# Gated products turned by transposing transfers, attention scores folded from two key blocks into one, and GpSimd's rows issued earlier

**Trace summary.** How to read it: one execution, slowest core, us unless ns; L and a number is a source line. 1 busy time by engine, 2 the same in 40 slices (tenths; PEclk the granted TensorE clock), 3 DMA queues, 4 the chain that set the end, 5 groups by cost and what they waited for, 6 DMA issues and landing times.

```text
span 2307.3 us, 34028 instructions; the slowest of 8 cores (2304.6 to 2307.5 us)
## 1 busy us (share of the span) xinstructions
PE 2240.4 (97%) x12118; PEld 1066.3 (46%) x12118; DVE 1029.4 (45%) x1558; ACT 657.7 (29%) x1126; POOL 576.3 (25%) x630
## 2 busy tenths in 40 slices
PE   6999999999999999999999999999999999999996
PEld 3544445444555444444444444444444444444443
DVE  5558887887997111121232422322312312315535
ACT  5447555766777101101112000000000000002433
POOL 0220000111776111111143122021021121124665
PEclk9999999999999999999999999999999999999998
DMA  9653152433121544344484364444433344364503
GB/s 236 166 92 65 29 92 40 74 56 64 32 54 29 101 77 79 66 81 83 92 205 78 65 118 73 75 80 83 74 73 73 74 78 88 73 110 73 92 10 137
DMA packets 33797, 192.60 MB, mean 83 GB/s; under 512 B 3681, under 2 KB 5089, under 8 KB 13665
## 3 DMA queue, kind: packets, MB, share of 16 engines
q0 software_dynamic: 23360, 154.94, 37.9%
q1 hardware_dynamic: 9554, 34.18, 4.4%
q10 hardware_dynamic: 720, 1.31, 0.2%
HBM read 336.96 MB, written 8.39 MB: 150 GB/s over the span
## 4 chain that ended last, share of the span: by engine, by line
PE 89%; DVE 5%; ACT 2%; issue 2%; POOL 0%; DMA 0%; DVEq 0%; SPq 0%; ACTq 0%; POOLq 0%
PE pb L608 53%; PE pb L616 13%; PE pb L1007 13%; PE pb L795 2%; ACT arena L1134 1%; DVE arena L1421 1%; DVE arena L1548 1%; PE pair L713 1%; PE pb L653 1%; DVE arena L1564 1%; PE pb L1030 1%; DVE arena L1456 1%; PE pb L727 0%; PE pair L717 0%; PE pair L672 0%
## 5 line engine op out<-in xcount | busy, mean ns | idle before, releaser
L608 PE MATMUL pb<-arena 128*128 128x512 bf16 x5632 | 1222.8, 379 | 1.1 <-DVE arena L1554 0.7
L608 PEld LDWEIGHTS pb<-arena 128*128 128x128 bf16 x5632 | 550.8, 98 | 667.0 <-issue 4.6
L616 PE MATMUL pb<-arena 128*128 128x512 bf16 (+1 forms) x1760 | 391.6, 376 | 0.0
L1007 PE MATMUL pb<-arena 128*128 128x512 bf16 x1408 | 305.2, 379 | 0.3 <-DVE arena L1745 0.3
L1342 ACT ACTIVATE arena<-pb 128x512 f32<-128x512 f32 x88 | 52.3, 597 | 781.6 <-DVE pb L1724 781.6
L616 PEld LDWEIGHTS pb<-arena 128*128 128x128 bf16 x1760 | 165.4, 98 | 187.0 <-issue 4.4
L1707 DVE TENSOR_TENSOR arena<-pb,arena 128x512 f32<-128x512 f32 x224 | 154.8, 691 | 217.0 <-PE pb L1007 144.7
L1007 PEld LDWEIGHTS pb<-arena 128*128 128x128 bf16 x1408 | 137.7, 98 | 166.9 <-issue 1.3
L1724 DVE TENSOR_TENSOR pb<-pb,arena 128x512 f32<-128x512 f32 x120 | 83.9, 700 | 284.1 <-PE pb L608 270.0
L1456 DVE SCALAR_TENSOR_TENSOR arena<-arena 128x1024 f32<-128x1024 f32 x132 | 172.5, 1307 | 15.6 <-ACT arena L1118 9.8
L1745 DVE TENSOR_TENSOR arena<-pb,arena 128x512 bf16<-128x512 f32 x88 | 60.9, 692 | 244.7 <-PE pb L608 244.7
(11 more groups left out here) (222 smaller groups left out, 1921.3 us busy)
## 6 DMA issues: line engine op xcount, KB each, us to landing
arena<-w_in POOLq DMA_DIRECT2D x52, 1024.0 KB, 9.9
arena<-w_gate POOLq DMA_DIRECT2D x22, 1024.0 KB, 9.1
arena<-w_up POOLq DMA_DIRECT2D x22, 1024.0 KB, 9.1
arena<-w_down POOLq DMA_DIRECT2D x20, 1024.0 KB, 9.1
arena<-xr SPq DMA_DIRECT2D x8, 1024.0 KB, 12.8
arena<-xpr SPq DMA_DIRECT2D x8, 1024.0 KB, 12.7
arena<-w_ssd_br POOLq DMA_DIRECT2D x8, 1024.0 KB, 9.0
arena<-w_o POOLq DMA_DIRECT2D x8, 1024.0 KB, 13.7
```

The source lines that it names most:

```text
L608: ins = e.matmul(out=bk[:, 0:MW], lhsT=wb[:, k, cb * 128:(cb + 1) * 128], rhs=src[:, k, tg * MW:(tg + 1) * MW], start=(k == 0), stop=(k == ...
L616: ins = e.matmul(out=bk[:, 0:b - a], lhsT=wb[:, k, cb * 128:(cb + 1) * 128], rhs=src[:, k, a:b], start=(k == 0), stop=(k == KC - 1))
L1007: ins = e.matmul(out=bk[:, 0:MW], lhsT=wdn[cp][0][:, k, cb * 128:(cb + 1) * 128], rhs=ACTT[:, ring + k, tg * MW:(tg + 1) * MW], start=(k = ...
```

**Starting point.**

| what | value |
|---|---|
| time, median of 3 (lowest to highest) | 2310.51 us (2309.2 to 2312.06) |
| profiled execution: its time / span of the slowest core | 2309.83 us / 2307.5 us |
| granted TensorE clock, by core | 0.995 to 0.996 of full |
| TensorE busy | 2240.4 us, 97% |
| VectorE busy | 1029.4 us, 45% |
| ScalarE busy | 657.7 us, 29% |
| GpSimd busy | 576.3 us, 25% |

**Computes.**

```python
D_MODEL, BATCH, SEQ, WINDOW, ATTN_BLOCK, CHUNK = 2048, 4, 2048, 128, 128, 128
# branch A: 16 heads of 64, 4 KV heads; 128-query blocks see the block before and their own
scores = jnp.einsum('bnqhgd,bnkhd->bnhgqk', qb, kw) * (HEAD_DIM ** -0.5)   # k over 256 keys
valid = (dist >= 0)[None] & (dist < WINDOW)[None] & (key_pos >= 0)          # 128 of the 256 keys
scores = jnp.where(valid[None, :, None, None], scores, -jnp.inf)
m = jnp.maximum(scores.max(axis=-1), sink)
e = jnp.exp(scores - m[..., None])
probs = e / (e.sum(axis=-1) + jnp.exp(sink - m))[..., None]
out = jnp.einsum('bnhgqk,bnkhd->bnqhgd', probs, vw)
out_a = attn @ w_attn_br[i]
# branch B: conv, SiLU, chunked SSD scan of 32 heads in 4 groups, 128-token chunks
xbc = jax.nn.silu(causal_depthwise_conv(xbc, conv_w[i], conv_b[i])).astype(f32)
y = ssd_chunked(xh, dt, a_neg, bm, cm)
y = (y + d_skip[i].astype(f32)[:, None] * xh).reshape(b, s, D_INNER)
y = rmsnorm(y * jax.nn.silu(z.astype(f32)), g_ssd[i], SSM_NORM_EPS).astype(x.dtype)
out_s = y @ w_ssd_br[i]
merged = jax.nn.sigmoid(g_a) * out_a + jax.nn.sigmoid(g_s) * out_s
h = h + merged @ w_o[i]
h = h + (jax.nn.silu(f @ w_gate[i]) * (f @ w_up[i])) @ w_down[i]
```

**Modification.** The mask is no longer added on TensorE, except for the first query block; the raw scores of the block before are copied over those of the own block wherever the own key lies ahead of the query, and maxima, exponentials and turns then work on one block of 128 keys. Behind the turns GpSimd splits the turned probabilities by the diagonal into the two operands for V with `affine_select`. In the SSD loop the turns by TensorE and the copies by ScalarE are replaced by a transposing transfer on SyncE's queue from `vg`, which has four buffers instead of two. The last turns of attention come one tick later, and GpSimd's `rows_of_a` one tick earlier.

```diff
@@ -231,7 +232,8 @@
         pre = [A.lo_alloc([128, 3 + TK], F32) for _ in range(NB)]
         cacc = [A.lo_alloc([128, TK], F32) for _ in range(NB)]
         ATT0 = A.lo
-        attE = [A.lo_alloc([128, 4, 256], BF16) for _ in range(2)]
+        attE = [A.lo_alloc([128, 4, 128], BF16) for _ in range(2)]
+        att_spare = [A.lo_alloc([128, 512], BF16) for _ in range(2)]
         attP = [A.lo_alloc([128, 8, 128], BF16) for _ in range(2)]
         attO = A.lo_alloc([128, 1024], BF16)
         P1 = A.lo
...
@@ -297,12 +300,13 @@
         A.lo = P2
         Btok_m = [A.lo_alloc([128, 128], BF16) for _ in range(2)]
         cbm = [A.lo_alloc([128, 128], BF16) for _ in range(2)]
+        vg = [A.lo_alloc([128, 512], BF16), vg_end]
         assert A.lo <= P3
         A.lo = P0
         Sd = A.lo_alloc([128, 512], F32)
         grow = [A.lo_alloc([128, 512], F32) for _ in range(2)]
         MT = [A.lo_alloc([128, 4, 128], BF16) for _ in range(2)]
-        vg = [A.lo_alloc([128, 512], BF16) for _ in range(2)]
+        vg += [A.lo_alloc([128, 512], BF16) for _ in range(2)]
         Rq = [dtv_w[:, k * NT * 32:(k + 1) * NT * 32].bitcast(BF16).rearrange("p (h l) -> p h l", h=4) for k in (1, 3, 4, 7)]
         Rq += [A.lo_alloc([128, 4, 128], BF16) for _ in range(NT - 4)]
         xd = [A.lo_alloc([128, 512], BF16) for _ in range(2)]
...
@@ -537,7 +540,7 @@
         assert len(SC_TICK) == 4 * NT
         PT_TICK = {t + 3: n for t, n in SC_TICK.items()}
         PV_TICK = {t + 5: n for t, n in SC_TICK.items()}
-        AT_TICK = {t + 6: n // 4 for t, n in SC_TICK.items() if n % 4 == 3}
+        AT_TICK = {t + 7: n // 4 for t, n in SC_TICK.items() if n % 4 == 3}
 
         LR_TICK = {DTM + 6 + 3 * i: i for i in range(4)}
         RQ_TICK = {DTM + 18 + c: c for c in range(4)}
...
@@ -709,22 +712,22 @@
                     if n == 0:
                         e.wait_ge(s_rope, len(ROPE))
                     bk = claim(prb, ("sc", n), "act")
-                    for hh in range(2):
-                        e.matmul(out=bk[:, hh * 512:(hh + 1) * 512], lhsT=identb, rhs=bc(maskb[0 if j else 1].unsqueeze(1), [128, 2, 256]), start=True, stop=False)
+                    if j == 0:
+                        for hh in range(2):
+                            e.matmul(out=bk[:, hh * 512:(hh + 1) * 512], lhsT=identb, rhs=bc(maskb[1].unsqueeze(1), [128, 2, 256]), start=True, stop=False)
                     for i in range(2):
                         for hh in range(2):
                             hs = slice(hh * 64, (hh + 1) * 64)
                             ins = e.matmul(out=bk[:, hh * 512 + i * 256:hh * 512 + (i + 1) * 256], lhsT=QT[hs, b * 4 + hp * 2 + i, j * 128:(j + 1) * 128],
-                                           rhs=KT[hs, b, j * 128:j * 128 + 256], start=False, stop=(i == 1))
+                                           rhs=KT[hs, b, j * 128:j * 128 + 256], start=(j > 0), stop=(j > 0 or i == 1))
                     ins.then_inc(s_pair, 1)
 
                 def probs_turned(n):
 
                     e.wait_ge(s_ex, n + 1)
                     bk = claim(paux, ("pt", n), "act").bitcast(BF16)
-                    for kb in range(2):
-                        for i in range(4):
-                            ins = e.transpose(out=bk[:, (kb * 4 + i) * 128:(kb * 4 + i + 1) * 128], in_=attE[n % 2][:, i, kb * 128:(kb + 1) * 128], identity=identb)
+                    for i in range(4):
+                        ins = e.transpose(out=bk[:, i * 128:(i + 1) * 128], in_=attE[n % 2][:, i, :], identity=identb)
                     ins.then_inc(s_paux, 1)
 
                 def values(n):
...
@@ -732,7 +735,7 @@
                     j, u = n // 4, n % 4
                     if n == 0:
                         e.wait_ge(s_vone, 1)
-                    e.wait_ge(s_paux_act, paux.freed(("pt", n)))
+                    e.wait_ge(s_pm, 2 * n + 2)
                     bk = claim(paux, ("pv", n), "dve")
                     for i in range(4):
                         for kb in range(2):
...
@@ -826,16 +829,6 @@
                             h = 2 * i + hh
                             ins = e.matmul(out=o[:, hh * 64:(hh + 1) * 64], lhsT=MT[h // 4][:, h % 4, :], rhs=xd[n % 2][:, h * 64:(h + 1) * 64], start=False, stop=(hh == 1))
                     ins.then_inc(s_yd, 1)
-
-                def v_turned(n):
-
-                    e.wait_ge(s_vg, n + 1)
-                    if n == 0:
-                        e.wait_ge(s_z_dve, zb.freed(("z", 1)))
-                    bk = claim(vtb, ("vt", n), "act").bitcast(BF16)
-                    for i in range(4):
-                        ins = e.transpose(out=bk[:, i * 128:(i + 1) * 128], in_=vg[n % 2][:, i * 128:(i + 1) * 128], identity=identb)
-                    ins.then_inc(s_vt, 1)
 
                 gmix_spread()
                 e.wait_ge(s_cstb, 1)
...
@@ -948,14 +939,11 @@
                         for cb in range(2):
                             for tg in range(NG):
                                 if pc == 0 and what == "sb" and cb == 0 and tg == 0:
-                                    e.wait_ge(s_vt_act, NS)
+                                    for q in range(4):
+                                        e.wait_ge(s_vt[q], 16 * (NS // 4))
                                 proj((what, pc, cb, tg), by, w, cb, nk, src, tg)
                                 if pc == 0 and what == "ga":
-                                    if (cb, tg) == (0, 0):
-                                        v_turned(NS - 2)
-                                    elif (cb, tg) == (0, 1):
-                                        v_turned(NS - 1)
-                                    elif (cb, tg) == (1, 1):
+                                    if (cb, tg) == (1, 1):
                                         rstd_spread()
                         end_chunk(ci)
                 e.drain().then_inc(s_end["pe"], 1)
...
@@ -1054,10 +1042,19 @@
                         e.wait_ge(s_u, i - NX + 1)
                     load_rows(i)
                 all_ended(e, 1)
-                for g in range(4):
-                    if g >= 2:
-                        e.wait_ge(s_vg, NT * (g - 1))
+
+                def norm_weights(g):
+
                     e.dma_start(out=grow[g % 2], in_=gss_d[g * 512:(g + 1) * 512].partition_broadcast(128)).then_inc(s_grow[g % 2], 16)
+
+                norm_weights(0)
+                norm_weights(1)
+                for n in range(NS):
+                    g, cs = n // NT, slice(n % NT * 128, (n % NT + 1) * 128)
+                    e.wait_ge(s_vg, n + 1)
+                    e.dma_start_transpose(out=XBX[:, 4 * g:4 * g + 4, cs], in_=vg[n % 4]).then_inc(s_vt[n % 4], 16)
+                    if n in (NT - 1, 2 * NT - 1):
+                        norm_weights((n + 1) // NT + 1)
                 all_ended(e, 2)
                 for m in range(KC):
                     e.dma_start(out=H[:, m, :], in_=xT_d[:, m, :]).then_inc(s_h[m], 16)
...
@@ -1131,7 +1128,7 @@
                     if n >= 2:
                         e.wait_ge(s_paux, paux.filled(("pt", n - 2)))
                     for i in range(4):
-                        ins = e.activation(out=attE[n % 2][:, i, :], in_=pair[:, i * 256:(i + 1) * 256], func=AF.Exp, scale=0.125, bias=a_[:, 1, i:i + 1])
+                        ins = e.activation(out=attE[n % 2][:, i, :], in_=pair[:, i * 256 + 128:(i + 1) * 256], func=AF.Exp, scale=0.125, bias=a_[:, 1, i:i + 1])
                     ins.then_inc(s_pair_act, 1)
                     e.activation(out=a_[:, 3, :], in_=a_[:, 2, :], func=AF.Exp).then_inc(s_ex, 1)
 
...
@@ -1140,7 +1137,7 @@
                     e.wait_ge(s_paux, paux.filled(key))
                     if n >= 2:
                         e.wait_ge(s_paux, paux.filled(("pv", n - 2)))
-                    e.activation(out=attP[n % 2], in_=paux.bank(key).bitcast(BF16).rearrange("p (i q) -> p i q", i=8), func=AF.Copy).then_inc(s_paux_act, 1)
+                    e.activation(out=attP[n % 2][:, 0:4, :], in_=paux.bank(key).bitcast(BF16)[:, 0:512].rearrange("p (i q) -> p i q", i=4), func=AF.Copy).then_inc(s_paux_act, 1)
 
                 def outputs_copy(j):
                     key = ("at", j)
...
@@ -1173,11 +1170,6 @@
                     e.wait_ge(s_ns_dve, snb.freed(("s", n - 1)))
                     e.wait_ge(s_yo, yob.filled(("yo", n - 1)))
                     e.activation(out=Sbf[:, g, :], in_=S32[:, g, :], func=AF.Copy).then_inc(s_sb, 1)
-
-                def v_copy(n):
-                    g, cs = n // NT, slice(n % NT * 128, (n % NT + 1) * 128)
-                    e.wait_ge(s_vt, vtb.filled(("vt", n)))
-                    e.activation(out=XBX[:, 4 * g:4 * g + 4, cs], in_=vtb.bank(("vt", n)).bitcast(BF16)[:, 0:512].rearrange("p (i l) -> p i l", i=4), func=AF.Copy).then_inc(s_vt_act, 1)
 
                 def z_tanh(n):
                     e.wait_ge(s_z, zb.filled(("z", n)))
...
@@ -1482,7 +1468,9 @@
                     e.wait_ge(s_pair, prb.filled(("sc", n)))
```

(43 more changed lines are left out.)

**After the run.** The edit cost 0.91% of the run time.

The changed kernel took 2334.93 us in the median of 4 runs (2322.94 to 2335.82) against 2311.28 us, a ratio of the means of 1.0091 with a 95% interval of 1.0057 to 1.0125: 21 us slower, where 30 us faster was forecast. The slowest cores hold a lower granted clock than any of before, and the cores, which were within 3 us of each other, now spread over 24 us.

A forecast was written before the change was run, and what follows sets the result against it. TensorE was taken as the bound, but not by much. Of 39.2 us of work removed from it, 9 us in the SSD loop and 21 in attention were counted: 2310.5 - 9 - 21 = 2280.5, predicted as 2281 us, range 2266 to 2300.

The forecast's parts named there:

- The work taken from TensorE (39.2 us): Attention and SSD loop: mask matmuls 17.0 us, half the probability turns 9.8 us, all gated-product turns 12.4 us leave TensorE.
- Half of the turned probabilities: Attention: half of the 256 turns of the probabilities leave TensorE, counted as 9.8 of 19.6 us.
- the scores' own chain: Attention: the chain that frees the scores' banks is no longer than before, though VectorE adds some 0.2 us 32 times.
- Of the 26.8 us in the attention stretch I count 21: Attention stretch: of 26.8 us of work taken from TensorE, 21 us were expected to shorten the kernel.
- nearly as loaded: Both stretches: after the cut VectorE is almost as busy as TensorE; before, 116.2 against 127.9 of 140 us in attention.
- The release of the scores' banks: Attention: freeing these banks takes no longer, with copy and reduction about 0.7 us each and shorter exponentials.
- Of the 12.4 us in the SSD loop I count 9: SSD loop: of 12.4 us of turns removed, 9 us come through, since VectorE leaves 4.5 of 60 us.
- The prediction's case for a slower kernel: SSD loop: transfers holding their queue 7 us, not under 5.6, would give about 2335 us; chance of slower 0.12.

**Why the prediction was wrong.**

The changed kernel was forecast at 2281 us, within 2266 to 2300, and took 2335 us against 2311 us before (ratio 1.0091, 1.0057 to 1.0125). Main cause: the change also moves the turns of attention's outputs from six to seven ticks behind a block's last scores, into a tick in which TensorE has just filled a bank with turned probabilities. The turns need that bank, so TensorE stood still until ScalarE had copied it, 18.4 us in four waits, the longest 7.9 us. With that one number put back the kernel ran at 0.9985 of the kernel before, 24 us faster than with it; with that number alone changed, the kernel before took 2334.5 and 2335.1 us in two of three executions, 23 us more, and 2355.9 in the third, in which four cores also lost some 20 us elsewhere. On the slowest cores of the changed kernel a lower clock came on top: behind the first long wait the granted clock of four cores stayed at about 0.8 for 170 us. The one execution of four in which every core had a mean clock of 0.988 or more took 2322.9 us. So of the 24 us some 15 (2322.9 less the 2308.4 with the number put back) are the waits and what directly follows them, and the rest goes with this clock, of which it is not shown that the waits set it off.

Of the 54 us between forecast and measured time, 24 are this tick, 15 are gain of the folded scores that did not come and 11 are gain of the transfers that did not come. About 4 are not placed.

- **The work taken from TensorE (39.2 us) was nearly right.** 17.0 us of mask matmuls and 12.4 us of turns in the SSD loop went as said. Half of the turned probabilities took 12.4 us at full clock, not half of 19.6, so that term was 7.2 instead of 9.8 us: four turns in a row took 0.39 us where eight had taken 0.61. The sum of work was never the trouble.
- **The moved tick was not in the sum at all.** The prediction followed the scores' own chain (maxima, exponentials, release of `pair`), and the sizes it took for that chain held: a predicated copy and a reduction of 0.69 us each against the 0.7 estimated, exponentials of 0.36 instead of 0.47 us, selections of 0.86 and 0.91 us against about 1. It did not lay out, tick by tick, who holds the two banks of the ring that turned probabilities, V's products and turned outputs share. That is the step that failed first, with 24 us.
- **"Of the 26.8 us in the attention stretch I count 21" was far too much.** With the folded scores alone and the turns at six ticks the kernel ran at 0.9972 of before (0.9962 to 0.9983), 6.5 us, and the stage before the SSD loop ended 3.3 us earlier. VectorE's work had become what the stage waits for: with 57 us of convolution taps left out as well the stage ended 16.7 us earlier again, while in the kernel before the same omission gave 1.1 us (one execution each). VectorE stood at 83% in that stretch before, and the prediction saw that it would be "nearly as loaded", but discounted it by a fifth only. The release of the scores' banks, which the prediction called no slower than before, kept TensorE waiting 14.0 us, the longest 4.0, where it had been 13.2 and 2.6. The clock was 0.97 to 1.00 where it had been 0.99 to 1.00; with the taps left out it still was 0.97 from 400 to 560 us, so it did not hold back those 16.7 us, and whether it took a part of the rest is not shown.
- **"Of the 12.4 us in the SSD loop I count 9" was more than double.** The loop with the transfers alone took 181.3 instead of 185.4 us. TensorE was busy 58.2 and VectorE 56.5 of 60 us in it; which of them bound it was not tested. And the gain was given back behind the loop, for which the prediction had no term: the last transfer landed after 23.2 us, beside weight loads of 1 MB, TensorE waited 5.0 us and its clock in that window was 0.94. The ratio was 1.0008. In the same execution the four cores on which TensorE waited at most 0.4 us ended 8 us earlier. With the loads held until the transfers had landed the kernel took 2306.9 us, 5 to 6 us less than before (ratio 0.9966, 0.9933 to 0.9998).
- **The prediction's case for a slower kernel named the measured time, 2335 us, by coincidence.** It supposed transfers of 7 us each that bound the loop. Their median from issue to landing was 2.4 us, the loop got shorter, and only the last one, which met the loads, was slow.

The Trainium skill, "DMA: Bandwidth & Descriptors", section "Queues, rings and completion order", says that each DMA engine takes turns between its queues packet by packet. By that rule a small transfer beside large loads shares the engines and waits for their packets; the trace agrees in direction (2.4 us in the median, 23.2 us beside loads of 1 MB with the DMA engines 0.90 busy over that time, gone when the loads were held), and the size of the delay is the trace's alone. Its page "TensorE: Matmul & The Clock Gate", section "A second HAM failure mode: psum-queue depth-cycling", tells of a kernel whose short idles between groups of matmuls made the clock swing between its two levels. The trace agrees in part: the clock was 1.00 until the stop of 7.9 us, the first long matmuls behind it took 631 to 634 ns on every core, and on four cores they then were back at 379. The other four do not fit a swing between two levels: their long matmuls took 437 ns one like the other, with a granted clock of 0.81. And the stop here was a single one of 7.9 us, no row of short idles.

What stays open: why four cores went to matmuls of 437 ns and the other four did not, for the same four waits (spans of 2325 to 2334 and of 2310 to 2323 us), and whether the waits set this off at all. Three of four executions of the changed kernel had such cores and none of the five compared with the turns put back; but the kernel before with the tick moved had the same kind of waits and, on the cores read, such matmuls only elsewhere: on one core from 2200 us on, with TensorE busy without a gap, and on another from 50 to 159 us, ahead of the first of the waits. What the tick costs without them is 15 us by the changed kernel (2322.9 against 2308.4) and 23 us by the kernel before. Open too is what bound the SSD loop behind the change, what the earlier `rows_of_a` of GpSimd is worth, which was never changed alone, and how fast the kernel is with both repairs, the turns put back and the loads held, which was not run.

**What to carry to other kernels.**

When a change moves a step in a schedule of ticks, write down for that tick which buffer of the ring the step takes and who still holds it; one tick cost 24 us here, more than three times the 6.5 us that the folded scores gave. TensorE was at 91% and VectorE at 83% in the same stretch, and taking work from TensorE alone brought 6.5 of some 24 us; so price such a change by the neighbour's chain, not by TensorE's rows. A small transfer whose landing gates the next stage should not be issued beside that stage's bulk loads: holding the loads for 3 us was worth about 7 here.

**What the runs showed of the hardware.**

- A stop of TensorE of 7.9 us at a full clock was followed on all eight cores by matmuls of 512 columns of 631 to 634 ns, where 379 is usual. On four of them the matmuls then took 437 ns each, up to about 610 us, with a granted clock of 0.81 although TensorE was 99% busy in most windows of 10 us; on the other four they were back at 379 ns, and the clock of 440 to 620 us was 0.90 to 0.93 with the later stops in it.
- With the tick moved in the kernel before, the slowest core had the same 437 ns from 2200 to 2300 us, where TensorE was busy all the time, and another core 435 ns from 50 to 159 us. So these slower matmuls also come without such a stop.
- Waits of 19.4 us in all on cores with a clock of 0.91 to 0.97 behind them made a kernel 23 us slower.
- A transposing transfer of 128 x 512 bf16 from SBUF to SBUF landed 2.4 us after its issue in the median of 32, and 15.4 to 25.3 us after it beside weight loads of 1 MB.
- A predicated copy of 128 x 512 in PSUM took 0.69 us, as long as the reduction of the same 512 columns.
